# Two conditioning slots move from layer 0's projections to its FFN

**Profiler page.** The page is one execution under the profiler, slowest core; times in us unless marked ns, Lnnn a source line. Parts: engine busy times, 40 slices in busy tenths (PEclk is TensorE's granted clock), DMA queues, the critical chain, the costliest instruction groups (busy, mean ns, idle before and its releaser), DMA issues.

```text
span 1941.7 us, 32403 instructions
## 1 busy us (share of the span) xinstructions
PE 1856.8 (96%) x12288; PEld 1571.9 (81%) x12288; DVE 1350.6 (70%) x2584; ACT 884.1 (46%) x1897; POOL 930.4 (48%) x770
## 2 busy tenths in 40 slices
PE   6999999999999999999999999998999999999997
PEld 3788988767778888888878878998877778888886
DVE  3366999666775979797697276698776857256445
ACT  2324788577443222222433353575577443333542
POOL 3226676111453355544533354777341655775643
PEclk9999999999999999999999999998999999999999
DMA  8452001300111323332332121111140313224331
GB/s 359 174 196 98 35 29 49 132 7 2 66 44 65 130 88 131 109 110 108 109 119 70 52 107 67 65 45 35 44 137 2 131 44 139 100 87 152 109 106 46
DMA packets 29465, 179.37 MB, mean 92 GB/s; under 512 B 3072, under 2 KB 6272, under 8 KB 10112
## 3 DMA queue, kind: packets, MB, share of 16 engines
q1 hardware_dynamic: 26640, 169.18, 24.0%
q10 hardware_dynamic: 2672, 8.13, 1.1%
HBM read 172.05 MB, written 5.24 MB: 91 GB/s over the span
## 4 chain that ended last, share of the span: by engine, by line
PE 71%; DVE 17%; issue 4%; ACT 3%; POOL 2%; DMA 2%; SPq 0%; DVEq 0%; ACTq 0%; POOLq 0%
PE PS L1374 24%; PE PS L1258 17%; PE PS L959 7%; PE PS L965 7%; DVE W L1794 3%; PE PS L1220 3%; PE PS L1196 3%; PE PS L1100 2%; PE PS L1180 2%; DMA WR<-in_weights 1%; PE PS L1186 1%; PE PS L876 1%; DVE W L2127 1%; DVE W L2085 1%; DVE X L1794 1%
## 5 line engine op out<-in xcount | busy, mean ns | idle before, releaser
L1374 PE MATMUL PS<-XH,WS 128*128 128x512 f32 x2016 | 540.7, 355 | 2.2 <-POOL WS L2545 2.2
L1374 PEld LDWEIGHTS PS<-XH,WS 128*128 128x128 f32 x2016 | 358.2, 189 | 56.0 <-POOL WS L2545 2.9
L1374 PE MATMUL PS<-XL,WS 128*128 128x512 f32 x1008 | 357.0, 354 | 0.0
L2545 POOL TENSOR_TENSOR WS<-WR,WS 128x1024 fp32r<-128x1024 f32 x78 | 191.4, 2454 | 257.4 <-ACT WS L1659 251.7
L1730 ACT ACTIVATE W<-PS,PR 128x768 f32<-128x768 f32 (+1 forms) x88 | 78.1, 887 | 415.5 <-PE PS L1374 355.9
L1374 PEld LDWEIGHTS PS<-XL,WS 128*128 128x128 f32 x1008 | 190.7, 189 | 26.4
L2361 DVE SCALAR_TENSOR_TENSOR W<-PS,PR,W 128x511 f32<-128x511 f32 (+1 forms) x132 | 82.9, 655 | 172.1 <-ACT W L1730 172.1
L965 PE MATMUL PS<-EU,XH 128*128 128x256 f32 x624 | 186.9, 301 | 1.5 <-ACT U L1497 1.5
L2473 POOL TENSOR_TENSOR WL<-WR,EU 128x512 fp32r<-128x512 f32 x96 | 128.7, 1368 | 117.1 <-ACT EU L1426 117.1
L965 PE MATMUL PS<-WL,XH 128*128 128x256 f32 x624 | 179.0, 288 | 0.0
L965 PE MATMUL PS<-EU,HL 128*128 128x256 f32 x624 | 176.8, 287 | 0.0
(11 more groups left out here) (235 smaller groups left out, 4226.6 us busy)
## 6 DMA issues: line engine op xcount, KB each, us to landing
WR<-in_weights SPq DMA_DIRECT2D x117, 1024.0 KB, 4.8
U<-in_weights SPq DMA_DIRECT2D x14, 1024.0 KB, 6.9
H<-in_weights SPq DMA_DIRECT2D x13, 1024.0 KB, 4.9
U<-in_bias SPq DMA_DIRECT2D x2, 1792.0 KB, 8.9
U<-in_x_cols SPq DMA_DIRECT2D x4, 512.0 KB, 14.8
H<-in_x SPq DMA_DIRECT2D x1, 2048.0 KB, 15.3
U<-in_ln_rows ACTq DMA_DIRECT2D x2, 1024.0 KB, 5.8
WR<-in_weights SPq DMA_DIRECT2D x4, 512.0 KB, 3.9
```

What stands on the lines that cost most here:

```text
L1374: mm = pe.matmul(PS[u.pos][:, lo:hi], w[:, part, k, :], src[:, k, lo:hi], start=(k == 0 and src is xh3 and part == 0), stop=(k == KT - 1 a ...
L2545: pool.tensor_tensor(ws5[:, u.c % 2, 1], half_slot(u), ws5[:, u.c % 2, 0], ALU.subtract).then_inc(w_low, 1)
```

**Timings so far.**

- median of 3 runs: 1943.43 us (1942.6 to 1945.43)
- profiled execution: 1943.54 us, span 1941.7 us
- TensorE busy: 1856.8 us, 96%
- VectorE busy: 1350.6 us, 70%
- ScalarE busy: 884.1 us, 46%
- GpSimd busy: 930.4 us, 48%
- HBM read: 172.05 MB

**Reference program.**

```python
for l in range(DEPTH):                       # DEPTH = 2, D_MODEL = 1024
    mod_x = (s_c @ w_mod[l] + b_mod[l])[:, None, :]      # 6 * 1024 values
    mod_c = s_cc @ w_mod[l] + b_mod[l]
    sa_x, ca_x, ga_x, sf_x, cf_x, gf_x = jnp.split(mod_x, 6, axis=-1)
    px = (h_x * (1.0 + ca_x) + sa_x) @ w_in[l]
    mix_x, mix_c = _token_mixers(px, pc, ...)
    h_x = _layer_norm(ALPHA * h_x + ga_x * (mix_x @ w_out[l]), ...)
    f_x = _conv_ffn(h_x * (1.0 + cf_x) + sf_x, ...)      # up, conv, SwiGLU, down
    h_x = _layer_norm(ALPHA * h_x + gf_x * f_x, ...)
    # layer 0 does the same for 256 context tokens, with the *_c values
```

**Patch.** Layer 0's slots 22 and 23, which hold half of `gf`, are no longer TensorE's. The projections spread 14 slots over the same parts instead of 16. In the FFN, VectorE sums these two first and then layer 1's sixteen; turns 7 and 17 get a slot as well, so that all turns from 2 to 20 but 12 have one. Counts of semaphores and the plan of places follow.

```diff
+GIVEN = 22
@@ mixer_jobs
-    extra = [(("mod", n // 24, n % 24, 0), ("mod", n, 0)) for n in range(MOD_FIRST, 24 + EARLY)] if l == 0 else []
+    extra = [(("mod", n // 24, n % 24, 0), ("mod", n, 0)) for n in range(MOD_FIRST, GIVEN)] if l == 0 else []
     mixed, n = own[:1], len(own) - 2
     for k, part in enumerate(own[1:]):
         mixed += [part] + extra[k * len(extra) // n:(k + 1) * len(extra) // n]
@@ mods_behind
     if l == 0:
-        return int(1 < j <= 20 and j not in (7, 12, 17))
+        return int(1 < j <= 20 and j != 12)
     return int(j in (2, 4, 15, 17))
@@ uses
-        nxt = list(range(EARLY, DOWN) if l + 1 < DEPTH else range(LATE, 24))
+        nxt = [(0, i) for i in range(GIVEN, 24)] + [(1, i) for i in range(EARLY, DOWN)] if l == 0 else [(1, i) for i in range(LATE, 24)]
@@ ring_plan
-        first = kind == "mod" and (l == 0 or key[2] < EARLY)
-        inner = kind in ("up", "down") or l > 0 and (kind == "mod" and not first or key in (("in", l, QC, 0), ("in", l, GC, 0)))
+        first = kind == "mod" and l == 0 and key[2] < GIVEN
+        inner = kind in ("up", "down") or kind == "mod" and not first or l > 0 and key in (("in", l, QC, 0), ("in", l, GC, 0))
@@ the order of the FFN's units
-            elif key[0] == "mod" and key[1] > 0 and key not in DOWN_SLOTS:
+            elif key[0] == "mod" and (key[1] > 0 or key[2] >= GIVEN) and key not in DOWN_SLOTS:
...
-                n_m = 25 + u.j
+                n_m = 24 * u.key[1] + u.j + 1
...
-                u.mac = 17 + u.j
-                release[u.key] = (mac_done, u.j + 1)
+                u.mac = 24 * u.key[1] + u.j - 7
+                release[u.key] = (mac_done, u.mac - (GIVEN - MOD_FIRST))
...
@@ fold_norm
-                dve.wait_ge(mod_done, (24, 24 + DOWN, 24 + LATE)[m])
+                dve.wait_ge(mod_done, (GIVEN, 24 + DOWN, 24 + LATE)[m])
```

More of the change, by code:

```diff
@@ L150, in uses @@
             for _ in range(mods_behind(l, j)):
-                u.append(("mod", 1, nxt.pop(0), 0))
+                u.append(("mod", *nxt.pop(0), 0))
         assert not nxt
@@ L649, in hybrid_backbone @@
                     ups.append(u)
-            elif key[0] == "mod" and key[1] > 0 and key not in DOWN_SLOTS:
+            elif key[0] == "mod" and (key[1] > 0 or key[2] >= GIVEN) and key not in DOWN_SLOTS:
                 u = Job()
-                u.kind, u.l, u.j, u.key = "mod", int(key[2] >= LATE), key[2], key
+                u.kind, u.l, u.j, u.key = "mod", int(key[1] > 0 and key[2] >= LATE), key[2], key
                 ups.append(u)
@@ L656, in hybrid_backbone @@
                 ups.insert(n + 2, ups.pop(n))
-        n_m = 24 + EARLY
+        n_m = GIVEN
         c = 0
@@ L703, in hybrid_backbone @@
         for key in DOWN_SLOTS:
-            release[key] = (mac_done, key[2] + 1)
+            release[key] = (mac_done, 17 + key[2] - (GIVEN - MOD_FIRST))
         k_tiles = [[] for _ in res]
@@ L775, in mods_done @@
         def mods_done(l):
-            return 24 * (l + 1) + (EARLY if has_ctx(l) else LATE - 24)
+            return GIVEN if l == 0 else 24 + LATE
         def half_slot(u):
@@ L887, in mod_sums @@
             def mod_sums(mac, out):
-                pe.wait_ge(mac_done, mac - (24 + EARLY - MOD_FIRST))
+                pe.wait_ge(mac_done, mac - (GIVEN - MOD_FIRST))
                 for jj in range(2):
@@ L1784, in mod_macs @@
                 wk = places[place].rearrange("p (k c) -> p k c", k=KT)
-                if mac - (24 + EARLY - MOD_FIRST) >= 3:
+                if mac - (GIVEN - MOD_FIRST) >= 3:
                     dve.wait_ge(mod_sum, MOD_FIRST + mac - 2)
```

**Estimate beforehand.** TensorE was taken as the limit in layer 0's projections and, only just, in its FFN. From 1943.4 us, -2.4 + 0.9 + 1 = -0.5 us; the stated forecast was 1942.5 us, 8 times in 10 between 1937 and 1948.5.

**Outcome.** The kernel needs nearly the same time, 0.32% more.

The changed kernel takes 1949.89 us (median of 7 runs, 1947.07 to 1951.94), the kernel before in the same comparison 1944.39 us (7 runs, 1942.6 to 1945.43). The ratio is 1.0032, 95% interval 1.0022 to 1.0042, which is 6.2 us with an interval of 4.3 to 8.2; the 5.5 us are the difference of the two medians. The profiled execution took 1951.94 us, the slowest of the seven; its span is 1950.1 us.

A forecast was written before the change was run, and what follows sets the result against it.

The forecast's parts named there:

- within 0.2%: Whole kernel: time changes by no more than 0.2% either way, chance 0.56.
- The sum of the forecast: Whole kernel: -2.4 us in the projections, +0.9 and +1 us in layer 0's FFN, together -0.5 us.
- Two slots fewer give 2.4 us in the projections: Layer 0's opening projections, TensorE the limit: each slot costs 1.00 us products and 0.22 us transposes; two fewer save 2.4 us.
- The stall moves rather than vanishes: Layer 0's projections: a slot's 6.91 us transfer wait, TensorE idle about 4 us, shifts to later slots; counted as nothing.
- The two slots cost TensorE 0.9 us in the FFN, and it slips 1 us more: Layer 0's FFN: some 0.4 us per slot, 0.9 for two; VectorE losing two catch-up turns delays TensorE 1 us more.
- One reading behind this step: Layer 0's FFN, VectorE: a first pair of multiplications takes 3.17 us where GpSimd works beside it, instead of 2.27.
- The case for slower that the forecast named: Layer 0's FFN: VectorE 0.9 us over pace in ten turns, backlog reaching TensorE through GpSimd's weight splits; 9 us lost, 1951 us.

**Why the prediction was wrong.**

The forecast was 1942.5 us, between 1937 and 1948.5, with "within 0.2%" as the likeliest case. It came out 0.32% slower. (The sum of the forecast, -0.5 us, would have given 1942.9 us, and not 1942.5.)

**The main cause was not in the sum at all.** The forecast counted what the two moved slots cost each engine and took everything else in the FFN as it was. But a slot is also a unit that takes a PSUM place. The FFN's units go through four places in turn; two more of them, 62 instead of 60, put the last unit into the place into which the gate of the FFN's residual is transposed next. TensorE, which before went on without a gap, waited 3.43 us for ScalarE's and VectorE's work on that last unit, and the transposes and products behind the wait took 6.61 us in place of 5.09. That is 4.9 us. It is shown from both sides: with the rotation turned back by two places and all the rest of the change kept, the kernel took 1945.23 us, ratio 1.0012 to before and 4.7 us less than the change; with the rotation turned in the kernel before and nothing moved, it took 1950.91 us, ratio 1.0040.

The Trainium skill, page "Perfetto Trace Analysis", section "Matmuls", says that independent groups of matmuls should rotate through different PSUM banks, so that one group's evacuation overlaps the next group's products. The traces agree: where the transposes came into the place of the last unit, TensorE stood idle for 3.43 us until that unit had been read out, and where they came into another, there was no gap.

**"Two slots fewer give 2.4 us in the projections": wrong, 0 us in the total.** The price of a slot was right, 1.00 us of products and 0.22 us of transposes, and two of them were removed. With only this part of the change made (two slots left out of the projections and computed nowhere), the kernel took 1943.5 us against 1943.52, ratio 1.0000, interval 0.9991 to 1.0008, which leaves out 2.4 us. In that trace the scan behind the projections began 2.5 us earlier and the attention behind the scan at the very time it did before, 369.1 us. The step that failed is to take what TensorE saves in the projections as saved at the end: the scan lies between, and no trace shows it passing the gain on. In the three profiled kernels with fourteen slots in the projections the scan began at 189.0 to 190.5 us, in the three with sixteen at 191.1 to 191.5; the attention began at 369.1, 369.3 and 372.0 us with fourteen and at 368.6, 369.1 and 370.4 with sixteen. What in the scan does so was not isolated. With two slots left out TensorE was busy there for 171.7 us at a mean granted clock of 0.98, before for 170.2 at 0.99, and idle for 8.4 us, before for 7.4.

**"The stall moves rather than vanishes": right.** TensorE's wait of 4.19 us for a slot's transfer at 72.6 us became one of 4.26 us at 83.5 us, behind the next short part.

**"The two slots cost TensorE 0.9 us in the FFN, and it slips 1 us more": right, 1.7 us against 1.9.** From the first regular up unit to the gate's transposes, waiting ahead of those taken off, it was 361.4 us before and 363.1 after. Some 0.9 of the 1.7 us are the two slots' own transposes, 0.44 us each. VectorE did lose its rests in two turns and fell behind from turn 7 on, as the forecast had it, but turn 12 let it catch up.

One reading behind this step was wrong. The forecast took 2.27 us for a first pair of multiplications without GpSimd beside it, and 3.17 us for one with it. In the trace of the kernel before, GpSimd is at work for 1.84 of those 2.27 us as well (from 664.84 us on), and pairs that start as GpSimd comes to rest take 0.60 us, as at 737.01 us. So the 0.9 us between the two are not the price of working beside GpSimd; no run here isolates that price.

**The case for slower that the forecast named, 1951 us by a backlog of VectorE worth 9 us, did not happen,** though the measured time lies near it. The backlog cost TensorE less than 1 us beyond the slots' own transposes. A right time is no evidence for a mechanism.

The sum by what the runs showed is 0 in the projections, 1.7 us in the FFN's turns and 4.9 us at the gate's transposes and the products behind them, 6.6 us; the ratio of the change says 6.2 us, interval 4.3 to 8.2. The profiled execution itself was 8.4 us longer in its span. In it layer 0's scan took 181.5 us, 3.9 us more than before; with the rotation turned back, which leaves the scan's code as it is, it took 178.9 us, so 2.6 of these 3.9 us are not the change's but differ from execution to execution.

**What to carry to other kernels.**

Work that moves into a rotating set of buffers also moves the rotation: count the units before and after, modulo the number of places, and look which place the last one leaves to the stage behind. When a stage's end is tight, a shift by a place can cost more than the work that was moved, here 4.9 us against 1.7. And a saving in one stage counts only if the stages behind pass it on: here the scan began up to 2.5 us earlier and ended no earlier. The cheapest test is to make that half of the change alone.

**What the runs showed of the hardware.**

The wait cost more than its length. The windows of TensorE's busy time and granted clock, after, around the wait (columns: window, length, busy us and count of TensorE, weight load, VectorE, ScalarE, GpSimd, then the granted clock, DMA share and GB/s):

```profile
954.00:958.60 4.60, 4.60 (x33) 4.29 (x31) 1.02 (x1) 0.76 (x1) 2.16 (x2) 1.00 0.00 0
958.60:962.20 3.60, 0.24 (x2) 0.03 (x1) 2.26 (x5) 3.33 (x5) 1.01 (x1) 1.00 0.57 191
962.20:969.00 6.80, 6.73 (x27) 5.56 (x28) 4.54 (x4) 2.50 (x5) 6.26 (x4) 0.75 0.13 54
969.00:974.00 5.00, 5.00 (x28) 4.25 (x27) 0.00 (x0) 0.41 (x1) 0.00 (x0) 1.00 0.62 213
```

The clock was full while TensorE idled, and its mean over the 6.8 us after work had begun again was 0.75, a mix of the full level of 2.4 GHz and the lower one of 1.2 GHz. The same windows of the kernel before, and then of the kernel before with its rotation turned, show 1.00 through the same work without the wait and 0.75 behind the wait:

```profile
954.00:959.00 5.00, 5.00 (x28) 4.09 (x27) 3.87 (x6) 3.50 (x5) 2.60 (x2) 1.00 0.58 213
```

```profile
955.00:958.50 3.50, 0.13 (x2) 0.00 (x0) 2.28 (x5) 3.33 (x5) 1.02 (x1) 1.00 0.69 215
958.50:965.20 6.70, 6.64 (x26) 5.64 (x27) 4.53 (x4) 2.50 (x5) 6.22 (x4) 0.75 0.11 46
```

The rows give that a price: 6.61 us instead of 5.09, 1.5 us on top of 3.43 us of idle time. The products alone fit the clock: 4.46 us are 0.75 of 5.93. The Trainium skill, page "TensorE: Matmul & The Clock Gate", section "HAM oscillation — how this bites in real kernels", tells that idle gaps between matmuls bring the clock down; the trace agrees, with the drop showing once the products run again.
